# Expert weights in 4 KB runs, the output weights unsplit as plain fp32, GpSimd's list unrolled

### Which function is being tuned?

```python
def moe_ffn(h, w_rg, b_rg, w_re, b_re, w_e_in, w_e_out):
    ...
    def expert_block(args):
        e, t, g = args
        a, u = jnp.split(h[t] @ w_e_in[e], 2, axis=-1)      # w_e_in[e]: 1024 x 1024
        return ((jax.nn.silu(a) * u) @ w_e_out[e]) * g[:, None]   # w_e_out[e]: 512 x 1024
    ...
    return jnp.zeros_like(h).at[slot_t].add(y.reshape(P, D))
```

### What does the change do?

The loads of w_e_in take two rows of 1024 columns for each partition instead of four rows of 512, and those of w_e_out likewise, so each contiguous run is 4 KB instead of 2 KB. Each product then fills two banks (a and u) in turn. The two pieces of w_e_out are no longer split: TensorE takes the raw piece and an unsplit hidden^T (64 columns) as plain fp32. The pieces of w_e_in go on as before, through split buffers 0, 1, 2, 1. The additions of a and u become one operation over both banks, the output goes straight from the banks to y_item on ScalarE. GpSimd's list is unrolled up to item 30, with the index columns read in place; the last ones stay in the loop with copies.

```diff
-    hdT = at("hiddenT", [P, 4, 2 * SLOTS], F32R, 45056)
-    yLo = at("y_low", [SLOTS, 2, 512], F32, 47104)
+    hdT = at("hiddenT", [P, 4, SLOTS], F32, 45056)
...
+    PLAIN = (4, 5)
+    STATIC = NE - 1
...
+    SPLIT_SLOT = (0, 1, 2, 1)
+    SPLIT_BEFORE = (0, 3, 2, 1)
+    def split_free(e, j):
+        return sub(e if j > 2 else e - 1, SPLIT_BEFORE[j]) + 1
...
+        def raw_free(e, j):
+            if isinstance(e, int) and e == 1:
+                sp.wait_ge(lo_done, E0 + j - NRAW + 1)
+            elif j in PLAIN:
+                sp.wait_ge(used, sub(e - 1, j) + 1)
+            else:
+                sp.wait_ge(lo_done, split_sub(e - 1, j) + 1)
         def item_weights(e, expert, before):
             for j in range(6):
-                src = (w_in_e[expert, :, 4 * (j % 2):4 * (j % 2) + 4, 512 * (j // 2):512 * (j // 2) + 512] if j < 4
-                       else w_out_e[before, :, :, 512 * (j - 4):512 * (j - 4) + 512])
+                src = (w_in_e[expert, :, 2 * j:2 * j + 2, :] if j < 4
+                       else w_out_e[before, :, 2 * (j - 4):2 * (j - 4) + 2, :])
...
-        with pool.Fori(3, n_items) as e:
+        for e in range(3, STATIC):
+            gather_item(e + 1)
+            scatter_item(e - 2)
+        with pool.Fori(STATIC, n_items) as e:
             next_gather(e)
             store_item(e - 2)
...
+        def y_out(e, end_sub, written):
+            act.wait_ge(used, end_sub + 1)
+            if written:
+                act.wait_ge(y_written, e * 16)
+            nc.scalar.activation(ySb[:], banks[0:SLOTS, 2:4, :], ACT.Copy).then_inc(y_drained, 1)
...
-        def item(e, second):
+        def item(e, second, third):
             item_hi(e, 0)
             silu(e - 1)
             item_hi(e, 1)
             if second:
-                y_low(e - 2, sub(e - 1, 4))
+                y_out(e - 2, sub(e - 1, 5), third)
             item_hi(e, 2)
-            hidden_high(e - 1)
+            hidden_copy(e - 1)
             item_hi(e, 3)
-            act.wait_ge(a_drained, e)
-            low_copy(sub(e, 1), aLo, 0, a_lo)
-            item_hi(e, 4)
-            item_hi(e, 5)
-            act.wait_ge(u_drained, e)
-            low_copy(sub(e, 3), uLo, 1, u_lo)
+            au_low(sub(e, 3))
             x_high(e + 1)
...
+        def out_product(e, item, r0):
+            pe.wait_ge(hh_copied, item + 1)
+            for j in range(2):
+                pe.wait_ge(raw_landed[r0 + j], 16 * (E0 // NRAW + e))
+                for kk in range(2):
+                    for half in range(2):
+                        last = mm(bank[2 + half][0:SLOTS, :], hdT[:, 2 * j + kk, :], raw[r0 + j][:, 2 * kk + half, :],
+                                  start=(j + kk == 0), stop=(j + kk == 2))
+                last.then_inc(used, 1)
...
         def item_products(e, second):
             pe.wait_ge(x_split, e + 1)
-            pe.wait_ge(a_drained, e)
+            pe.wait_ge(au_drained, e)
             for j in range(2):
-                product(sub(e, j), slot_of(j)[1], 0, xT, 4 * j, j == 0, j == 1)
+                product(split_sub(e, j), SPLIT_SLOT[j], 0, xT, 2 * j, j == 0, False)
             hidden_T(e - 1)
-            pe.wait_ge(u_drained, e)
-            for j in range(2):
-                product(sub(e, 2 + j), slot_of(2 + j)[1], 1, xT, 4 * j, j == 0, j == 1)
+            for j in range(2, 4):
+                product(split_sub(e, j), SPLIT_SLOT[j], 0, xT, 2 * j, False, j == 3)
             x_transpose(e + 1)
             if second:
-                pe.wait_ge(y_drained, (e - 1) * 2)
-            out_product(e - 1, sub(e, 4), 4)
+                pe.wait_ge(y_drained, e - 1)
+            out_product(e, e - 1, 4)
```

More of the change, by code:

```diff
@@ L280, in build_layer @@
     xT = at("xT_item", [P, KD, 2 * SLOTS], F32R, 4096)
[L281 to L285, removed]
+    auLo = at("au_low", [SLOTS, 2, FE], F32, 8192)
+    auS = at("au_sum", [SLOTS, 2, FE], F32, 12288)
+    aA = at("a_silu", [SLOTS, FE], F32, 16384)
     hid = at("hidden", [SLOTS, FE], F32, 18432)
-    hdT = at("hiddenT", [P, 4, 2 * SLOTS], F32R, 45056)
-    yLo = at("y_low", [SLOTS, 2, 512], F32, 47104)
+    hdT = at("hiddenT", [P, 4, SLOTS], F32, 45056)
     ySb = at("y_item", [SLOTS, 2, 512], F32, 51200)
@@ L295, in build_layer @@
     l2b = at("ln2_b", [P, D], F32, 94208)
-    bank = [ctx.enter_context(nc.psum_tensor(f"bank{b}", [P, 512], F32)) for b in range(8)]
+    banks = ctx.enter_context(nc.psum_tensor("banks", [P, 8, 512], F32))
+    bank = [banks[:, b, :] for b in range(8)]
     def sem(name):
@@ L330, in build_layer @@
     row_cp, x_norm, x1_ready, nit_ready = sem("row_copied"), sem("x_normalised"), sem("x1_ready"), sem("items_counted")
[L331 to L335, removed]
+    idx_cp, x_landed, x_trans, x_hi, x_split, au_lo, au_drained, silu_ok, hid_ok = (
+        sem(n) for n in ("idx_copied", "x_landed", "x_transposed", "x_hi", "x_split", "au_low_copied",
+                         "au_drained", "silu_done", "hidden_done"))
+    h_tr, hh_copied, y_drained, y_written, fills_done = (
+        sem(n) for n in ("hidden_transposed", "hidden_copied", "y_drained", "y_written", "fills_done"))
     yg_in = [sem(f"y_rows_in{t}") for t in range(3)]
@@ L458, in build_layer, with split_sub @@
     E0 = N0 + 4
+    assert E0 % NRAW == 0 and E0 % NSPL == 0
+    PLAIN = (4, 5)
+    STATIC = NE - 1
     def sub(e, j):
         return E0 + 6 * (e - 1) + j
-    def slot_of(j):
-        return (E0 + j) % NRAW, (E0 + j) % NSPL
+    def split_sub(e, j):
+        return E0 + 4 * (e - 1) + j
+    SPLIT_SLOT = (0, 1, 2, 1)
+    SPLIT_BEFORE = (0, 3, 2, 1)
+    def split_free(e, j):
+        return sub(e if j > 2 else e - 1, SPLIT_BEFORE[j]) + 1
     @block.sync
@@ L496, in _, with pair @@
                 sp.dma_start(bf_col[:], i["b_in"][0, FGATE:FGATE + FH].rearrange("(p a) -> p a", a=1)).then_inc(wf_in, 16)
+        def pair(r):
+            return r[:].rearrange("p a b -> p (a b)").rearrange("p (k n) -> p k n", k=2)
         for n in range(4):
-            send(N0 + n, w_in_e[0, :, 4 * (n % 2):4 * (n % 2) + 4, 512 * (n // 2):512 * (n // 2) + 512])
+            s = N0 + n
+            sp.wait_ge(lo_done, s - NRAW + 1)
+            sp.dma_start(pair(raw[s % NRAW]), w_in_e[0, :, 2 * n:2 * n + 2, :]).then_inc(raw_landed[s % NRAW], 16)
+        def raw_free(e, j):
[5 more added lines that the diff above has]
+                sp.wait_ge(lo_done, split_sub(e - 1, j) + 1)
         def item_weights(e, expert, before):
             for j in range(6):
-                src = (w_in_e[expert, :, 4 * (j % 2):4 * (j % 2) + 4, 512 * (j // 2):512 * (j // 2) + 512] if j < 4
-                       else w_out_e[before, :, :, 512 * (j - 4):512 * (j - 4) + 512])
+                src = (w_in_e[expert, :, 2 * j:2 * j + 2, :] if j < 4
+                       else w_out_e[before, :, 2 * (j - 4):2 * (j - 4) + 2, :])
                 if not isinstance(e, int):
                     src = src.rearrange("e p k n -> (e p) k n")
-                sp.wait_ge(lo_done, sub(e, j) - NRAW + 1)
-                sp.dma_start(raw[slot_of(j)[0]][:], src).then_inc(raw_landed[slot_of(j)[0]], 16)
+                raw_free(e, j)
+                sp.dma_start(pair(raw[j]), src).then_inc(raw_landed[j], 16)
         item_weights(1, 1, 0)
@@ L522, in _ @@
         for j in range(2):
[L523 to L526, removed]
+            sp.wait_ge(lo_done, split_sub(items - 1, j) + 1)
+            sp.dma_start(pair(raw[j]), w_out_e[bass.ds(last, 1), :, 2 * j:2 * j + 2, :].rearrange("e p k n -> (e p) k n")
+                         ).then_inc(raw_landed[j], 16)
         y3 = scratch["y"].rearrange("(t c) d -> t c d", c=2)
@@ L710, in _, with gather_item, scatter_item @@
         pool.wait_ge(idx_ready, 1)
[L712 to L718, removed]
-        yd = scratch["y"]
+        yd = scratch["y"]
+        def gather_item(e):
+            if e:
+                pool.wait_ge(x_trans, e)
+            nc.gpsimd.indirect_dma_start(xg[:], None, h2d[:, :], bass.IndirectOffsetOnAxis(ap=idx[:, e:e + 1], axis=0),
+                                         bounds_check=T - 1, oob_is_err=False).then_inc(x_landed, 16)
+        def scatter_item(e):
+            pool.wait_ge(y_drained, e + 1)
+            nc.gpsimd.indirect_dma_start(yd[:, :], bass.IndirectOffsetOnAxis(ap=row[:, e:e + 1], axis=0),
+                                         ySb[:].rearrange("p a b -> p (a b)"), None,
+                                         bounds_check=2 * T - 1, oob_is_err=False).then_inc(y_written, 16)
+        gather_item(0)
         def hold(place=0):
@@ L728, in next_gather @@
             nc.gpsimd.tensor_copy(idx1[:], idx[:, bass.ds(e + 1, 1)]).then_inc(idx_cp, 1)
-            pool.wait_ge(idx_cp, e + 2)
+            pool.wait_ge(idx_cp, e + 1 - STATIC)
             pool.wait_ge(x_trans, e + 1)
@@ L735, in store_item @@
         def store_item(e):
-            if not isinstance(e, int) or e > 0:
-                pool.wait_ge(y_written, 16 * e)
```

(128 more changed lines are left out.)

### What does the profiler show before the change?

The page is one execution under the profiler, slowest core; times in us unless marked ns, Lnnn a source line. Parts: engine busy times, 40 slices in busy tenths (PEclk is TensorE's granted clock), DMA queues, the critical chain, the costliest instruction groups (busy, mean ns, idle before and its releaser), DMA issues.

```text
span 1332.6 us, 14213 instructions
## 1 busy us (share of the span) xinstructions
PE 1085.3 (81%) x4460; PEld 752.7 (56%) x4460; DVE 963.6 (72%) x1069; ACT 694.6 (52%) x734; POOL 647.2 (49%) x348
## 2 busy tenths in 40 slices
PE   5688899888999999998845788888888788888850
PEld 2355677566786666686634555555555565555540
DVE  3968642456653333456785999999999999999967
ACT  3654231231322222332223688888888788888842
POOL 0423920200010000001804999998999979998740
PEclk8798999998997555697956999999999999999885
DMA  9676333244636100136424799999999999999923
GB/s 333 241 256 233 110 111 135 85 137 146 229 92 214 63 0 0 63 127 205 130 103 124 267 370 363 370 364 367 368 366 366 370 353 366 374 366 368 355 97 118
DMA packets 151813, 303.33 MB, mean 228 GB/s; under 512 B 10740, under 2 KB 10788, under 8 KB 151270
## 3 DMA queue, kind: packets, MB, share of 16 engines
q1 hardware_dynamic: 142040, 282.75, 60.1%
q0 software_dynamic: 9744, 20.19, 5.1%
HBM read 299.97 MB, written 14.73 MB: 236 GB/s over the span
## 4 chain that ended last, share of the span: by engine, by line
PE 33%; POOL 24%; DMA 17%; issue 12%; DVE 10%; ACT 2%; POOLq 1%; SPq 0%; ACTq 0%; DVEq 0%
POOL x_item L732 10%; DMA x_item<-scratch_h,slot_token_now 9%; PE bank L1671 6%; PE bank L1677 6%; PE bank L1673 4%; DMA w_raw<-in_w_in 3%; POOL scratch_y L743 2%; POOL slot_token_now L728 2%; POOL slot_row_now L739 2%; DVE w_lo L1033 2%; PE bank L1704 2%; ACT w_hi L782 1%; DMA scratch_y<-y_item,slot_row_now 1%; DMA w_raw<-in_w_ada 1%; PE bank L1829 1%
## 5 line engine op out<-in xcount | busy, mean ns | idle before, releaser
L1538 DVE TENSOR_TENSOR w_lo<-w_raw,w_hi 128x2048 fp32r<-128x2048 f32 x188 | 432.8, 2315 | 15.6 <-ACT w_hi L939 15.6
L939 ACT ACTIVATE w_hi<-w_raw 128x2048 fp32r<-128x2048 f32 x188 | 354.9, 1904 | 2.1 <-PE bank L1943 1.4
L1033 DVE TENSOR_TENSOR w_lo<-w_raw,w_hi 128x2048 fp32r<-128x2048 f32 x72 | 173.3, 2425 | 136.6 <-ACT w_hi L782 136.4
L782 ACT ACTIVATE w_hi<-w_raw 128x2048 fp32r<-128x2048 f32 x72 | 136.6, 1912 | 209.0 <-PE bank L1677 92.4
L1943 PE MATMUL bank<-w_lo,xT_item 128*128 128x512 f32 x512 | 155.5, 426 | 89.9 <-DVE w_lo L1538 89.9
L732 POOL DMA_INDIRECT x_item<-scratch_h,slot_token_now x32 | 218.5, 6829 | 15.9 <-DMA scratch_y<-y_item,slot_row_now 11.4
L1943 PEld LDWEIGHTS bank<-w_lo,xT_item 128*128 128x128 f32 x512 | 89.0, 192 | 154.8 <-DVE w_lo L1538 142.0
L1940 PE MATMUL bank<-w_hi,xT_item 128*128 128x512 f32 x512 | 149.2, 414 | 6.5 <-ACT w_hi L939 2.6
L1671 PE MATMUL bank<-w_hi,h_hi 128*128 128x512 f32 x384 | 142.1, 411 | 12.7 <-ACT w_hi L782 12.3
L1940 PEld LDWEIGHTS bank<-w_hi,xT_item 128*128 128x128 f32 x512 | 93.4, 192 | 39.4 <-issue 17.0
L728 POOL COPY slot_token_now<-slot_token 64x1 int32 (+1 forms) x32 | 107.7, 3366 | 5.7 <-DMA x_item<-scratch_h,slot_token_now 5.6
(11 more groups left out here) (438 smaller groups left out, 1753.4 us busy)
## 6 DMA issues: line engine op xcount, KB each, us to landing
w_raw<-in_w_e_in SPq DMA_DIRECT2D x128, 1024.0 KB, 5.6
w_raw<-in_w_e_out SPq DMA_DIRECT2D x64, 1024.0 KB, 6.3
w_raw<-in_w_in SPq DMA_DIRECT2D x32, 1024.0 KB, 8.0
w_raw<-in_w_ada SPq DMA_DIRECT2D x24, 1024.0 KB, 6.6
bias_rows<-in_b_in SPq DMA_DIRECT2D x16, 256.0 KB, 4.8
w_raw<-in_w_ret_proj SPq DMA_DIRECT2D x4, 1024.0 KB, 19.2
w_raw<-in_w_fox_proj SPq DMA_DIRECT2D x4, 1024.0 KB, 20.7
w_raw<-in_w_o SPq DMA_DIRECT2D x4, 1024.0 KB, 5.1
```

Source lines behind the costliest of these rows:

```text
L782: nc.scalar.activation(whi[n % NSPL][:], raw[n % NRAW][:], ACT.Copy).then_inc(hi_done, 1)
L939: nc.scalar.activation(whi[ss][:], raw[rs][:], ACT.Copy).then_inc(hi_done, 1)
L1033: V.tensor_tensor(wlo[n % NSPL][:], raw[n % NRAW][:], whi[n % NSPL][:].bitcast(F32), ALU.subtract).then_inc(lo_done, 1)
L1538: V.tensor_tensor(wlo[ss][:], raw[rs][:], whi[ss][:].bitcast(F32), ALU.subtract).then_inc(lo_done, 1)
```

### How long did it take before?

| what | value |
|---|---|
| median time of 3 runs | 1334.5 us |
| profiled execution | span 1332.6 us |
| busy, share of the span | PE 81%, DVE 72%, ACT 52%, POOL 49% |
| 900 to 1250 us, in the expert loop: gathers of an item's rows | 20 (so 17.5 us for each item) |
| the same stretch: w_lo subtractions | 120, 2278 ns each |
| the same stretch: DMA | 128.04 MB, mean 366 GB/s, hardware queue 99.3% of 16 engines |

### What happened to the run time?

Run time went up by 0.99%.

The changed kernel takes 1349.0 us (median of 4 runs, 1346.16 to 1353.8), the kernel before 1334.0 us in the same comparison: ratio 1.0099, 95% interval 1.007 to 1.0129. It is slower by 1%.

What follows compares the result with a forecast made beforehand. TensorE was to bound the changed loop through a closed chain of 18.0 us, about 18.2 with hand-overs, against 17.5: +21 us over some 30 items, about 3 more at the end, 1358 us. Forecast 1357 us, range 1320 to 1380.

Steps and rivals of the forecast that it cites:

- VectorE bounds the kernel before: Expert loop before the change: VectorE busy 340.6 of 350 us, an item taking 17.5 us.
- VectorE and ScalarE fall to about 12 us an item: Expert loop: two subtractions of 2.27 us leave VectorE's item, two roundings of 1.90 us leave ScalarE's; both about 12 us.
- The plain product: Output product on TensorE: eight unsplit matmuls of 512 columns, about 0.87 us each, 7.0 us against 3.8 split.
- TensorE's own work: TensorE's work per item in the expert loop, forecast to grow from about 13 to 16.2 us.
- The chain: Closed round through TensorE's list and piece 3's split: 6.3 plus 11.7 us, 18.0 an item against 17.5.
- The longer runs: Loads of expert weights: longer runs ease the DMA engines a little, which should not bound the loop afterwards.
- the hand-overs: Expert loop: waits passed between engines, raising the item from 18.0 to about 18.2 us.
- the end of the loop: Last item of the expert loop: its unsplit product and wider sums add about 3 us.
- The way that I had named to the other side: Piece 3's rounding and subtraction overlap more; TensorE's 16.2 or transfers' 16.9 us set the pace: 1315 us; faster 0.22.

### Why was the prediction right, and where its sum was off?

The main cause of the measured outcome: taking the split off the output weights relieved VectorE, which had set 17.54 us an item, and closed a longer chain of 18.09 us through TensorE. Each item brings four pieces of w_e_in (0 to 3), which are split, and two of w_e_out. The eight plain fp32 matmuls of an item take 7.01 us where sixteen split ones took about 3.8, and in the same round piece 3, which shares a split buffer with piece 1, waits for ScalarE's copy of the hidden rows, for its rounding (1.92 us) and for its subtraction (2.30 us). The profile's chain of waits in the changed kernel runs round this loop, 18.10 us from one item to the next. Over 29 items this makes +16.0 us (+15.5 measured, with a few items of both kernels that are longer for other reasons), against a difference of 11.7 between the two profiled spans and 15.0 between the medians; in the profiles the start and the end of the expert part give back 3.7.

- That VectorE bounds the kernel before: right. It was busy 340.6 of 350 us, and in this stretch no engine waited for a weight transfer. With GpSimd's list unrolled alone in the kernel before, GpSimd fell from 89% to 29% busy, the item stayed at 17.54 us and the kernel gained only 0.3% (0.9974, interval 0.996 to 0.9989).
- That VectorE and ScalarE fall to about 12 us an item: right, 11.4 and 10.7 (221.1 and 206.6 us of 350, with 18.09 us an item).
- The plain product: forecast at 0.87 us for each matmul of 512 columns and 7.0 us for eight, from 0.43 us for 256 columns in another part of the kernel. It took 7.01 us. TensorE's own work was forecast to grow from about 13 to 16.2 us an item; with the tails of its groups it was busy 14.5 us before and 16.7 after. With half of these matmuls left out, the item fell from 18.09 to 16.2 us in the middle of the loop and the kernel took 1289.6 us (one run).
- The chain, from an item's low half of piece 1 back to the next item's: forecast at 6.3 us from the low half of piece 1 to that of piece 3, and 11.7 for the rest. Measured 6.25 and 11.85. With nothing changed but ScalarE's order, so that the rounding of piece 3 no longer stands behind the copy of the hidden rows, the item fell to 17.27 us and the kernel took 1317.6 us, 1.4% faster than the kernel before. A swap that takes no work away gives back 0.8 us an item only where a chain of hand-overs, and not an engine's own work, sets the pace.
- The longer runs: that they ease the DMA engines and bound nothing was right. With 2 KB runs put back into the changed kernel the item stayed at 18.09 us (1352.9 us in all). So with GpSimd's list worth at most a small gain and the runs nothing in the steady loop, what remains for the loss is the unsplit product and the order around it. The split product was not put back alone beside the other two parts. That the unsplit product costs the 0.55 us is argued from the chain, whose forecast terms add up to within 0.1 us of the measured item, and from the runs with half of the product and with the swap.

What was mis-sized are two terms of the sum, which came to 1358 us against 1349: the hand-overs and the end of the loop. I added 0.2 us an item for hand-overs to a chain of 18.0 us that mostly held them already, because its pieces were measured from start to start; it measured 18.09. That made +0.7 us an item and +21 us in all, where it was +0.55 an item and +15.5 over the 29 items. And I charged the end of the loop with +3 us; it measured -0.8. The last output product is indeed slower, but in the kernel before TensorE waited there 2.8 us for VectorE's product of the hidden rows and then 3.3 us for their split, behind the last weight splits and the output sums on VectorE. In the changed kernel only a wait of 1.1 us for ScalarE's copy is left. A further -2.9 us, for which the sum had no term, comes ahead of the steady loop, where VectorE is relieved too. From the third x transposes to the fourth are 21.3 us before and 18.1 after. In this stretch of the kernel before VectorE is busy 20.7 of 21.05 us; two of its subtractions take 8.3 us together instead of 4.5, beside elementwise operations of GpSimd. The changed kernel has two subtractions fewer in that item. Shorter gathers are not the reason: with GpSimd's list unrolled alone the same step stayed at 21.3 us.

The way that I had named to the other side, an overlap of piece 3's split that brings the kernel to about 1315 us, is near what the swap in ScalarE's list reached (1317.6 us). The nearness of the times is in part chance: the item came to 17.27 us and not to the 16.2 or 16.9 named there, TensorE still waited 0.8 us in each for piece 3's subtraction, and the rest came from ahead of the steady loop and from items of the kernel before that were longer than the others. With that one instruction in another place the same change is 1.4% faster than the kernel before, instead of 1% slower.

### What carries over to other kernels?

Before moving work from a full engine to one with room, follow the receiving engine's list once around the loop and add the hand-overs from start to start: TensorE had 18% of the time free, but not in one piece. In an in-order list, an instruction that waits for another engine (here a copy of 0.4 us) should stand behind the ones that could start already and that others are waiting for. And of several engines that are nearly equally full, relieving one that does not end the wait brings next to nothing (0.3% for GpSimd here).

### What did the runs show of the hardware?

At about the same busy share the DMA engines moved more with longer runs: 366 GB/s at share 1.03 with 2 KB runs (kernel before), and 394 GB/s at share 1.02 with 4 KB runs (half of the output product left out). And at the same rate they were busy less: the changed kernel, with the same 18.09 us an item, moved 357 GB/s at share 0.94 with 4 KB runs and 358 GB/s at share 1.00 with 2 KB runs.

GpSimd's instructions were longest beside a full VectorE. A gather of 64 rows took 7.4 us in the kernel before, 3.0 us with the list unrolled and VectorE just as full, and 0.95 us in the changed kernel, where VectorE is 63% busy. A copy of one index column averaged 3.4 us in the kernel before. In its loop most took 4.2 us; one that started at 763.71 us, 0.3 us into two successive subtractions, ended at 767.92, and the subtractions ended at 767.88. Three took 0.20 us (at 1067.17, 1077.94 and 1244.32 us), and no subtraction was running when they started. The Trainium skill, page "SBUF — State Buffer", section "SBUF: two separate sides", says that VectorE and GpSimd share one pair of SBUF ports as an exclusive lock, held for a whole instruction, also where a VectorE operation with two SBUF inputs meets a GpSimd operation that reads SBUF. The subtractions of before, with two SBUF inputs, and the index copies are of these kinds, and the trace agrees (4.2 us beside subtractions, 0.20 us without one). Why the unrolled list alone shortened the gathers from 7.4 to 3.0 us, beside an equally busy VectorE, was not tried and stays open.
